# A hybrid decoder trunk: ring of 17 gather buffers, weights laid out as runs, projections taken up one stage later

## What was changed

1. `RING` is 17 instead of 14. The 12 KB a partition for it come from the memory that is set aside for GpSimd's DMA descriptors (`dynamic_dma_scratch_size`), 4096 instead of 16384 bytes a partition.
2. The host lays `w_in`, `w_out`, `peer_wq`, `w_ple_gate` and `w_ple` out unit by unit, so that a partition's part of a unit is one run (16 KB for 1024 rows). `stream` loads it in pieces of 4096 bytes instead of 2048. `wdt` gets an array of its own, and a partition's part of it is one piece of 512 bytes instead of eight of 64.
3. ScalarE and VectorE do the background up to one stage further before they wait for a projection: for unit u up to `after[u]`, which is `in{u + 1}.0` instead of `in{u}.3`, and likewise for the `out` and `q` units and the last units of each kind. The stages `z0s` and `z1s` move accordingly. In `embed` and in the last part ScalarE does one more call of `background` before it waits for VectorE's denominator.

What is computed, the order of the foreground work on each engine and the list of rows stay as they are.

```diff
-    RING = 14
+    RING = 17
...
     for u in range(U_GB):
         mix_stages += [(f"in{u}.{m}", 2) for m in range(TPU)]
-        if u >= U_Z:
-            mix_stages += [(f"z{u - U_Z}s", 2)]
-    mix_stages += [("cum0", 2), ("cum1", 2)]
+        if u == U_Z + 1:
+            mix_stages.insert(-3, ("z0s", 2))
+    mix_stages += [("cum0", 2), ("z1s", 2), ("cum1", 2)]
+
+    after = {u: f"in{u + 1}.0" for u in range(U_OUT)}
+    after[U_Z + 1] = "cum0"
+    after[U_OUT - 1] = "ssd0a"
+    after.update({U_OUT + i: f"out{i + 1}.0" if i < 3 else "norm1.a" for i in range(4)})
+    after.update({U_Q + i: f"q{i + 1}.0" if i < 3 else "score" for i in range(4)})
...
-        win_v = w_in.rearrange("l (k p) n -> p (l k) n", p=P)
+        win_v = w_in.rearrange("l u p m -> p (l u) m")
+        wdt_v = w_in_dt.rearrange("l p m -> p l m")
...
             def stream(src, par, turn, pos):
...
-                sp.dma_start(wbuf[:, par, 0:src.shape[1], :], src).then_inc(w_in_sem[par].sem, 16)
+                sp.dma_start(wbuf[:, par, 0:src.shape[1] // NW, :].rearrange("p k n -> p (k n)"), src,
+                             max_dma_last_dim=4096).then_inc(w_in_sem[par].sem, 16)
...
-                        src = win_v[:, layer * KT:(layer + 1) * KT, IN_COLS[u]:IN_COLS[u] + NW]
+                        src = win_v[:, layer * U_OUT + u, :]
...
-                sp.dma_start(wdt[:, :, :], win_v[:, layer * KT:(layer + 1) * KT, D_IN - HEADS:D_IN]).then_inc(small.sem, 16)
+                sp.dma_start(wdt.rearrange("p k n -> p (k n)"), wdt_v[:, layer, :]).then_inc(small.sem, 16)
...
                 for i in range(XT // TPU):
-                    background(f"in{U_XBC + i}.3")
+                    background(after[U_XBC + i])
                     s.wait_ge(proj.sem, proj.at(turn, pos0 + U_XBC + i + 1))
                     s.copy(xbc_in[:, i * TPU:(i + 1) * TPU, MCONV_K - 1:], ppt[:, (U_XBC + i) % 2]).then_inc(xbc_cp.sem, 1)
...
                     s.activation(etmp[:, :, :].rearrange("p a b -> p (a b)"), pp[:, 0].rearrange("p a b -> p (a b)"),
                                  ACT.Exp, scale=-1.0).then_inc(pg_exp.sem, 1)
+                    background(f"e{2 * n + 1}")
                     s.wait_ge(pg_den.sem, pg_den.at(turn, 2 * n0 + n + 1))
...
                 for i in range(4):
                     n, g = divmod(i, 2)
-                    background(f"out{i}.1")
+                    background(after[U_OUT + i])
                     v.wait_ge(proj.sem, proj.at(turn, pos0 + U_OUT + i + 1))
...
-    nc = _bacc.Bacc("TRN2", target_bir_lowering=False, num_devices=1)
+    def units(w, rows, cols):
+        out = [w[:, r:r + rows, c:c + W].reshape(w.shape[0], rows // 128, 128, W).transpose(0, 2, 1, 3)
+               for c in cols for r in range(0, w.shape[1], rows)]
+        return _np.stack([o.reshape(w.shape[0], 128, -1) for o in out], axis=1)
...
+    laid["w_in"] = units(w_in, D, cols)
...
+    nc = _bacc.Bacc("TRN2", target_bir_lowering=False, num_devices=1, dynamic_dma_scratch_size=4096)
```

More of the change, by code:

```diff
@@ L134, in trunk @@
     T = HB * P
-    D_IN = w_in.shape[2]
     HEADS = dt_bias.shape[1]
@@ L160, in trunk @@
     U_HC, U_Z, U_GB = U_GC + 2, U_GC + 4, U_GC + 6
-    IN_COLS = [4 * D + NW * i for i in range(XT // TPU)] + [D, D + NW, 2 * D, 2 * D + NW, 3 * D, 3 * D + NW, 0, NW]
     U_IN = 0
-    U_OUT = len(IN_COLS)
+    U_OUT = U_GB + 2
     U_Q = U_OUT + 4
@@ L491, in embed @@
                     n, g = divmod(i, 2)
-                    view, kt = ((wg_v, KT), (wp_v, PT))[g]
-                    stream(view[:, layer * kt:(layer + 1) * kt, n * NW:(n + 1) * NW], i % 2, turn, pos0 + i)
+                    stream((wg_v, wp_v)[g][:, 2 * layer + n, :], i % 2, turn, pos0 + i)
             def mix(turn, half, layer, early):
@@ L547, in _ @@
             load_gain(norm_ple_w[1:2, :])
[L548 removed]
             for n in range(2):
[L550 removed]
+                sp.dma_start(w_ple_all[:, :, n * NW:(n + 1) * NW], wp_v[:, 2 + n, :].rearrange("p (k n) -> p k n", n=NW)
+                             ).then_inc(last_w[2], 16)
+            for n in range(2):
+                sp.dma_start(wbuf[:, n, :, :].rearrange("p k n -> p (k n)"), wg_v[:, 2 + n, :],
+                             max_dma_last_dim=4096).then_inc(last_w[n], 16)
             sp.dma_start(final_gain, final_norm_w.rearrange("(o d) -> o d", o=1).to_broadcast([P, D])).then_inc(s_final_gain, 16)
@@ L709, in mix @@
                 for i in range(2):
-                    background(f"in{U_GC + i}.3")
+                    background(after[U_GC + i])
                     s.wait_ge(proj.sem, proj.at(turn, pos0 + U_GC + i + 1))
@@ L714, in mix @@
                 for i in range(2):
-                    background(f"in{U_Z + i}.3")
+                    background(after[U_Z + i])
                     s.wait_ge(proj.sem, proj.at(turn, pos0 + U_Z + i + 1))
@@ L719, in mix @@
                     sigmoid(zs[:, i * TPU:(i + 1) * TPU, :], z_sig.sem)
-                background("cum0")
+                background("z1s")
                 s.wait_ge(d_raw.sem, d_raw.at(turn, 1))
@@ L782, in mix @@
                         scores(i - 1)
-                    background(f"q{i}.3")
+                    background(after[U_Q + i])
                     s.wait_ge(proj.sem, proj.at(turn, pos0 + U_Q + i + 1))
@@ L822, in last_block @@
                                  scale=-1.0).then_inc(last_exp, 1)
+                    background(f"last{b}.e")
                     s.wait_ge(last_den, 2 * b + n + 1)
@@ L1040, in mix @@
                     tiles = slice(i * TPU, (i + 1) * TPU)
-                    background(f"in{U_HC + i}.3")
+                    background(after[U_HC + i])
                     v.wait_ge(proj.sem, proj.at(turn, pos0 + U_HC + i + 1))
@@ L1079, in mix @@
                     tiles = slice(i * TPU, (i + 1) * TPU)
-                    background(f"in{U_GB + i}.3")
+                    background(after[U_GB + i])
                     v.wait_ge(proj.sem, proj.at(turn, pos0 + U_GB + i + 1))
```

34 lines of the change are left out of this document (21 added, 13 removed).

## The computation

```python
h = h + hybrid_mixer(rmsnorm(h), w_in, ..., w_out)
#   proj = xn @ w_in (1024 x 5648), split into gb, gc, hc, z, xbc, dt
#   conv group: rmsnorm(gb * causal_conv3(gc * hc));  SSD group: Mamba-2 scan of silu(conv4(xbc)), gated by silu(z)
#   concat(conv, ssd) @ w_out (2048 x 1024)
h = h + peer_ffn(rmsnorm(h), wq, keys, u, v)
#   per token 8 heads x top 16 of 128 x 128 product keys = 128 experts:
#   act = gelu(u[expert] . x);  out = sum(gate * act * v[expert])
h = h + sigmoid(rmsnorm(h) @ w_ple_gate) * (p @ w_ple)
```

## Baseline

| | |
|---|---|
| timed runs | 3863.53, 3879.76, 3895.33 us (median 3879.76) |
| profiled execution | 3861.46 us, of which the span from first to last instruction is 3859.7 us |
| busy share of the span | PE 64%, DVE 72%, POOL 64%, ACT 11% |
| moved by DMA | 1266.94 MB, 1073.87 MB of it by the gathers (queue q0), 191.42 MB by loads from SyncE (queue q1) |
| mean granted TensorE clock | 0.818 |

### Profiler output for the unedited kernel

How to read it: one execution, slowest core, us unless ns; L and a number is a source line. 1 busy time by engine, 2 the same in 40 slices (tenths; PEclk the granted TensorE clock), 3 DMA queues, 4 the chain that set the end, 5 groups by cost and what they waited for, 6 DMA issues and landing times.

```text
span 3859.7 us, 25966 instructions
## 1 busy us (share of the span) xinstructions
PE 2487.8 (64%) x8260; PEld 1507.2 (39%) x8260; DVE 2761.8 (72%) x5325; ACT 434.2 (11%) x896; POOL 2451.0 (64%) x2057
## 2 busy tenths in 40 slices
PE   8969001797489746876688646776679631353477
PEld 7846001574246215753355226652345210111132
DVE  3232888647866988877878878867778878768744
ACT  2111000111101101011111011111111000000011
POOL 0000388447864777777865777777765778777764
PEclk9979555898699977997799978987799965676699
DMA  4403499799998999999999999999999998999996
GB/s 160 158 22 120 153 341 336 257 354 344 336 390 318 355 347 401 375 405 345 357 405 348 349 355 393 379 388 337 348 405 340 349 375 312 365 389 409 403 369 238
DMA packets 392681, 1266.94 MB, mean 328 GB/s; under 512 B 40656, under 2 KB 42080, under 8 KB 392032
## 3 DMA queue, kind: packets, MB, share of 16 engines
q0 software_dynamic: 294912, 1073.87, 74.1%
q1 hardware_dynamic: 97632, 191.42, 13.4%
HBM read 1263.05 MB, written 2.10 MB: 328 GB/s over the span
## 4 chain that ended last, share of the span: by engine, by line
PE 36%; POOL 32%; DMA 11%; issue 9%; DVE 8%; ACT 2%; SPq 2%; POOLq 0%; DVEq 0%; ACTq 0%
POOL ring L589 32%; PE pp L1398 11%; PE pv L1329 8%; DMA ring<-in_peer_v_dram,idx_c 6%; PE pp L1522 6%; PE pp L1490 5%; DVE ring L878 2%; PE pp L1381 2%; DMA wbuf<-in_w_out_dram 2%; DMA dall<-in_d_skip_dram 1%; DMA ring<-in_peer_u_dram,idx_c 1%; SPq L519 1%; DVE arena L1023 1%; DMA wbuf<-in_w_ple_gate_dram 1%; PE pm L1409 1%
## 5 line engine op out<-in xcount | busy, mean ns | idle before, releaser
L589 POOL DMA_INDIRECT ring<-in_peer_u_dram,idx_c x1024 | 1280.4, 1250 | 862.9 <-DVE idx_c L920 435.0
L589 POOL DMA_INDIRECT ring<-in_peer_v_dram,idx_c x1024 | 1169.4, 1142 | 507.2 <-issue 280.1
L1329 PE MATMUL pv<-ring,diag 128*128 128x512 f32 x1792 | 1014.9, 702 | 734.6 <-DMA ring<-in_peer_v_dram,idx_c 642.5
L878 DVE SCALAR_TENSOR_TENSOR ring<-ring,xf 128x1024 f32<-128x1024 f32 x1024 | 1226.5, 1224 | 208.3 <-DMA ring<-in_peer_u_dram,idx_c 202.5
L1329 PEld LDWEIGHTS pv<-ring,diag 128*128 128x128 f32 x1792 | 359.9, 215 | 1308.7 <-DMA ring<-in_peer_v_dram,idx_c 631.1
L886 DVE SCALAR_TENSOR_TENSOR h<-ring,gl,h 128x1024 f32<-128x1024 f32 x576 | 740.2, 1285 | 154.7 <-DMA ring<-in_peer_v_dram,idx_c 137.7
L1398 PE MATMUL pp<-xnT,wbuf 128*128 128x256 f32 x2816 | 637.1, 388 | 23.2 <-DMA wbuf<-in_w_in_dram 23.1
L1398 PEld LDWEIGHTS pp<-xnT,wbuf 128*128 128x128 f32 x2816 | 549.0, 195 | 123.2 <-issue 47.2
L1344 PE MATMUL pp<-ident,arena 128*128 128x128 f32 x160 | 33.6, 397 | 350.8 <-DVE arena L931 350.8
L1490 PE MATMUL pp<-wbuf,arena 128*128 128x512 f32 x512 | 233.3, 615 | 10.7 <-DMA wbuf<-in_w_out_dram 10.7
L1522 PE MATMUL pp<-xnT,wbuf 128*128 128x256 f32 x1024 | 230.9, 382 | 1.1 <-ACT xnT L652 1.1
(11 more groups left out here) (203 smaller groups left out, 1762.8 us busy)
## 6 DMA issues: line engine op xcount, KB each, us to landing
wbuf<-in_w_in_dram SPq DMA_DIRECT2D x44, 2048.0 KB, 16.1
wbuf<-in_w_out_dram SPq DMA_DIRECT2D x16, 2048.0 KB, 18.9
wbuf<-in_peer_wq_dram SPq DMA_DIRECT2D x16, 2048.0 KB, 19.5
ring<-in_peer_u_dram,idx_c POOLq DMA_INDIRECT x1024, 6.8
ring<-in_peer_v_dram,idx_c POOLq DMA_INDIRECT x1024, 6.6
wbuf<-in_w_ple_gate_dram SPq DMA_DIRECT2D x6, 2048.0 KB, 24.2
arena<-in_peer_keys_dram SPq DMA_DIRECT2D x4, 1024.0 KB, 22.6
h<-in_x_dram SPq DMA_DIRECT2D x1, 2048.0 KB, 7.6
```

What stands on the lines that cost most here:

```text
L589: g.indirect_dma_start(out=ring[:, slot % RING, :], out_offset=None, in_=u_rows if who == "u" else v_rows, in_offset=bass.IndirectOffsetOn ...
L878: v.scalar_tensor_tensor(out=ring[:, slot % RING, :], in0=ring[:, slot % RING, :], scalar=1.0, in1=xf[:, b, :], op0=ALU.mult, op1=ALU.mult ...
L1329: mm = t.matmul(pv[:, n * NW:(n + 1) * NW], diag[:, q % 2, j, :], ring[:, slot % RING, n * NW:(n + 1) * NW], start=first, stop=last)
```

## Measured

| | before | after |
|---|---|---|
| median (lowest to highest), four runs each | 3873.30 us (3863.53 to 3895.33) | 3771.84 us (3752.52 to 3789.00) |
| profiled execution, its span | 3861.46, 3859.7 us | 3773.15, 3771.4 us |

The kernel is about 104 us faster, where 92 were forecast as the sum and 3780 us as the time. In e1 and e4 the medians of the two sets lie some 10 us closer together than the ratio says; there both are given.

What follows compares the result with a forecast made beforehand. POOL's issue of gathers was taken as the pace, with 310 us of ring waits recoverable at most. Terms 30 + 10 + 39 + 8 + 5 = 92 us gave 3770 to 3788, stated as 3780 us; range 3695 to 3855.

Steps and rivals of the forecast that it cites:

- POOL and the three kinds of stretches: Gather stretches: DMA near its ceiling, POOL at its own pace (0.308 us between gathers), or both idle, the real losses.
- Results later: ScalarE's diagonals ready before TensorE asks: 30 us in turn 1, 5 us each in turns 2 and 3.
- The price: VectorE and ScalarE free a projection's PSUM buffer 3.1 us later; covered, so nothing; uncovered 93 us.
- Three more buffers: POOL up to three gathers further ahead at nine places, turn starts included: 4.35 us each, 39 us.
- Weights in pieces: 4096-byte pieces save 8 us of DMA time over turns 1 to 3; wdt's fewer pieces save 5 in turn 1.
- 4 KB of descriptors: Smaller descriptor memory for POOL's gathers costs nothing, since only some 4.6 gathers are under way at once.
- Rival 3: Slower, 3978 us: smaller descriptor memory adds to each gather on POOL, 0.1 us making 190 us; chance 0.07.
- its second form: If fewer than four gathers fitted the descriptor memory, POOL would wait 2.2 us each for landings, losing several times more.
- Turns 2 and 3: Gains there: 5 us each from earlier results, 3 each from weight pieces, plus shorter ring waits; 33 us.
- the prediction's own sign: Turns 2 and 3 should run at 380 GB/s; staying at 370 would mean rival 2.
- rival 2: DMA already the bound in turns 2 and 3, only turn 1 gains, half given back: 3858 us; chance 0.15.
- Rival 1: Earlier consumer and deeper ring help each other, ending more ring waits: 190 us gained, 3690 us; chance 0.14.

Runs made afterwards that it cites:

- e1: Kernel before with only the later taking up of projections by ScalarE and VectorE; ring of 14, old weights: 3815.52 us, ratio 0.9835.
- e4: Kernel before with only ScalarE's calls moved, without its z units; VectorE keeps its order: 3826.70 us, ratio 0.9868.
- e6: Changed kernel with the ring back at 14, descriptor memory still 4096 bytes: 3793.94 us, ratio 0.9816.
- e7: Changed kernel with the old layout of the weights and wdt, pieces of 2048 bytes: 3794.06 us, ratio 0.9797.
- e8: Changed kernel with 1024 bytes of descriptor memory instead of 4096, ring of 17: 3826.27 us, ratio 0.9892.
- e5: The changed kernel timed once more, nothing altered, as yardstick of its set: 3763.53 us, ratio 0.9731.
- e10: Changed kernel with background rows moved from the SSD stages (weight 6 for 8) to the query stages (4.5 for 3): 3710.74 us, ratio 0.9598.

## Afterwards

### Why the prediction came out as it did

The time fell where the prediction put it. In turn 1 it fell by the mechanism that it named first. Elsewhere several steps missed and their errors offset, so that the sum came out close is in part luck.

- **POOL and the three kinds of stretches: held in turn 1.** The time between gathers is 0.308 us as before, and more than half of the gain came in turn 1, where TensorE and POOL both stood.
- **Results later, 40 us: right mechanism, one half left out.** Alone it gives 64 us (53 by the medians). The 30 us for the late diagonals in turn 1 were sized well: ScalarE's calls alone bring 26 there (e4). VectorE's calls, to which the prediction gave a price and no gain, bring 20 more. The price, put at nothing, is small. In turn 1 TensorE has no gap from 680 to 840 us. In turns 2 and 3 it waits 6.3 us in all until VectorE has taken up the last `in` unit (L1440, released by L1090; 8.8 us in e1, none there in the kernel before or in e4).
- **Three more buffers, 39 us: mis-sized, and wrong at the turn starts.** Alone it gives 13 us. The prediction counted nine places of 4.35 us, three of them the turn starts, where the wait was to be halved; there it grew from 8.3 to between 11.0 and 14.3 us, because the numbering starts again and 512 leaves 2 over. With the other parts in place the ring is worth 33 us, close to the 39, but not by the places counted. In the last part, where 13 us were counted, the ring waits do fall (28 us in e6, 13 and 14 with 17 buffers), but the time hardly: 742 us in e6, 734 and 740 with 17 buffers.
- **Weights in pieces, 8 + 5 us: too small.** Leaving the runs out costs 26 us. The wait for the small loads, 8.4 us before, grows once the diagonals are early (13.6 us in e1, 17.2 in e7), so the 5 us taken for it were too few. TensorE's waits for weights in turns 2 and 3 were put at nothing; whether that was wrong stays open, as e7 is longer there by its gather instructions and not by ring waits. That a unit lands in two thirds of the time came only in part: 14.1 us for 16.1 (`w_in`, 0.88), 14.2 for 18.9 (`w_out`, 0.75) and for 19.5 (`wq`, 0.73).
- **4 KB of descriptors at nothing: held, with the wrong cover.** See e8. Rival 3 did not happen, and its second form, POOL waiting for landings, is what 1024 bytes bring.
- **Turns 2 and 3: near the number, not by the mechanism.** The prediction had 33 us there, most of it from waits that end; it came to 20, and 35 in e5, while the ring waits did not fall (161 us before and after, 166 in e5). The gather instructions are what got shorter. In the runs that have both the weights as runs and part 3, with 4096 bytes of descriptors, these instructions take 1217 to 1242 us in the two turns, in all others 1253 to 1286; the reason is open. So the nearness is luck. The rate is 373 and 374 GB/s (377 and 376 in e5) instead of 380, which by the prediction's own sign leans to rival 2, DMA as the bound. e10 refutes that: the same turns at 382 and 383 GB/s. The prediction also weighed a rule of the Trainium skill for it ("DMA: Bandwidth & Descriptors", Specifications: about 358 GB/s for one NeuronCore); e10 runs some 25 GB/s above that over 1660 us. The figure that the same page measured with one core streaming alone, 425 GB/s (section Bandwidth), is the one that these rates stay under.
- **Rival 1, parts that help each other,** was given 0.14. The measured total lies between the forecast's sum and rival 1's 190 us, and much closer to the sum. Ring waits ended at 277 us where about 250 were forecast.

Against the parts taken alone, the sum had 24 us too little for part 3 and 30 too much for the ring (26) and the weights (4): 92 + 24 - 30 = 86. The remaining 18 us up to 104 may be what the parts give each other; the runs' uncertainty of 24 does not settle it.

### What to carry to other kernels

An engine that works in program order and stands in a wait delays everybody who waits for what it has queued behind it: price such a move for each engine whose calls move, not only by the wait that is most visible. Terms that shorten waits in one chain need not add, so test a part both alone and by leaving it out; a wait can grow once its neighbour is gone, as that for the small loads did. Look at the pacing engine's own instructions as well as at its waits: here they gave 28 of 92 us, which no term had. And a ring whose size does not divide the list loses its depth wherever the numbering starts again.

### What the runs showed of the hardware

The mean busy share of the DMA engines does not tell how much room is left: it reads 0.98 at 371 GB/s in turn 2 before, 0.97 at 373 and 0.97 at 374 after, and 0.99 at 382 and 0.98 at 383 in e10. The prediction read 0.98 as nearly full.

A smaller descriptor memory leaves the shortest gather instruction as it is (932 ns) and appears as idle time between gathers: 119 us more of it with 1024 bytes, and none with 4096 against 16384 (593.6 us in 1930 gaps, before 584.0 in 1898).

Where weights stream, gathers take far longer to land than their median of 6.6 us says: from 1440 to 1680 us in the changed kernel, where weights stream, the medians from issue to landing are 17.6 us for u rows and 17.3 for v rows, and 5.9 and 6.2 from 1690 to 1800. With 1024 bytes of descriptors they are 11.5 and 10.0 us from 1440 to 1680 us, with at most 6 under way instead of 16.
